# Expert weights in a one-core decoder layer: two places on chip for the down chunks, and first loads placed earlier

### What is the reference?

```python
h = rms_norm(x, norm); p = h @ w_in                 # all projections, and three gates
x = x + (sum(sigmoid(gate[n]) * (o[n] @ w_branch[n]) for n in range(3))) @ w_out
logits = rms_norm(x, norm_ffn) @ w_router + b_router
top_val, top_e = top_k(logits, 4); p = softmax(top_val)
for e in range(32):                                 # tokens that chose e, weighted by p
    gate, up = split(x_e @ w_gate_up[e] + b_gate_up[e])      # 1024 x 2048
    gate = minimum(gate, 7); up = clip(up, -7, 7)
    x_e += p * (((up + 1) * gate * sigmoid(1.702 * gate)) @ w_down[e] + b_down[e])   # 1024 x 1024
y = rms_norm(x, norm_final)
```

### Which lines change?

The four down chunks get a second home in the arena, in parts that the earlier stages no longer use, and even and odd experts take the two homes in turn; some small tiles move to make room. Down of expert v is now loaded right after gate and up of expert v. The first loads (gate and up of expert 0, down of experts 0 and 1) no longer all wait for the end of the output projection: each is issued at the step of the merge after which its place is free. A slot of the earlier ring that held gate weights is given back when the gate's product is done rather than the branch's. The loops of SyncE and TensorE over the experts handle two experts in a round.

```diff
-        Sw = area(M0 + 8960, 3, P)
-        SwT = area(M0 + 9344, 3 * P)
-        brow = area(M0 + 9728, FF)
+        Sw = area(Z0 + 7680, 3, P)
+        SwT = area(Z0 + 8064, 3 * P)
+        brow = area(Z0, FF)
...
+        down_at = (tuple((KD + j) * 2048 for j in range(DN)), (HT0, Z0 + 3136, Z0 + 5184, OT0))
...
-                        first = old[0] == "g" and old[-1] == "0"
                         nth = MERGE_ORDER.index(int(old[1] if old[0] == "g" else old[2]))
-                        sp.wait_ge(S("br_ps"), KD * nth + (4 if first else KD))
+                        if old[0] == "g":
+                            sp.wait_ge(S("gate_ps"), KD * nth + (4 if old[-1] == "0" else KD))
+                        else:
+                            sp.wait_ge(S("br_ps"), KD * nth + KD)
...
+            def up_chunk(v, e, j):
+                sp.wait_ge(S("gu_free"), v * KD + (j + 1))
+                sp.dma_start(ring[:, j, :], w_gate_up[0, bass.DynSlice(e, 1), j * P:(j + 1) * P, :]
+                             .rearrange("o p n -> (o p) n")).then_inc(S(f"up{j}_loaded"), 16)
...
+            def load_gate_up(v, e):
+                for j in range(KD):
+                    up_chunk(v, e, j)
+                expert_biases(v, e)
+
+            def down_chunk(free, e, home, j):
+                sp.wait_ge(S("dn_free"), free * DN + (j + 1))
+                r0 = j * 2 * P
+                sp.dma_start(area(down_at[home][j], 2, D),
+                             w_down[0, bass.DynSlice(e, 1), r0:r0 + 2 * P, :]
+                             .rearrange("o (c p) n -> p (o c) n", p=P)).then_inc(S(f"down{home}{j}_loaded"), 16)
+
+            def load_down(v, e, home):
                 for j in range(DN):
+                    down_chunk(v - 1, e, home, j)
...
-            sp.wait_ge(S("x1_ps"), KD)
-            sp.wait_ge(S("pool_stored"), 16 * 7)
...
-                load_gate_up(v0, 0)
-                load_down(v0, 0)
+                sp.wait_ge(S("gate_ps"), 24)
+                up_chunk(v0, 0, 5)
+                down_chunk(v0, 1, 1, 0)
+                sp.wait_ge(*after("xrT_ps", KD))
+                down_chunk(v0, 1, 1, 1)
+                sp.wait_ge(S("pool_stored"), 16 * 7)
+                down_chunk(v0, 0, 0, 1)
+                down_chunk(v0, 0, 0, 2)
+                sp.wait_ge(S("merge_step"), 17)
+                down_chunk(v0, 1, 1, 2)
+                sp.wait_ge(S("br_ps"), 24)
+                for j in (2, 3, 4):
+                    up_chunk(v0, 0, j)
+                sp.wait_ge(S("x1_ps"), 4)
+                for j in (6, 7):
+                    up_chunk(v0, 0, j)
+                sp.wait_ge(S("x1_ps"), KD)
+                expert_biases(v0, 0)
+                for j in (0, 1):
+                    up_chunk(v0, 0, j)
+                down_chunk(v0, 0, 0, 0)
+                down_chunk(v0, 0, 0, 3)
+                down_chunk(v0, 1, 1, 3)
                 sp.wait_ge(*after("passes_known", 1))
                 sp.reg_load(passes, npass[0:1, 0:1])
                 load_gate_up(v0 + 1, 1)
-                with sp.Fori(0, NE - 2) as e:
-                    v = sp.snap(q * NE + e)
-                    e1, e2 = sp.snap(e + 1), sp.snap(e + 2)
-                    load_gate_up(v + 2, e2)
-                    load_down(v + 1, e1)
-                load_down(v0 + (NE - 1), NE - 1)
+                with sp.Fori(0, NE // 2 - 2) as e2:
+                    for u in range(2):
+                        v, e = sp.snap(q * NE + e2 * 2 + (u + 2)), sp.snap(e2 * 2 + (u + 2))
+                        load_gate_up(v, e)
+                        load_down(v, e, u)
+                for u in range(2):
+                    load_gate_up(v0 + (NE - 2 + u), NE - 2 + u)
+                for u in range(2):
+                    load_down(v0 + (NE - 2 + u), NE - 2 + u, u)
...
-                with pe.Fori(0, NE - 1) as e:
-                    v, g = pe.snap(q * NE + e), pe.snap(q * (NE + 1) + e)
+
+                def expert(v, g, home, turns):
                     transpose_act(v)
                     gate_up(v + 1, g + 1,
                             {1: lambda: spread(v), 5: lambda: (pe.wait_ge(S("y_added"), v * 4 + 4), transpose_choice(v)),
                              6: lambda: gather(g + 2, v + 1)})
                     transpose_tokens(g + 2)
-                    down(v)
+                    down(v, home, turns)
+
+                with pe.Fori(0, NE // 2 - 1) as e2:
+                    for u in range(2):
+                        expert(pe.snap(q * NE + e2 * 2 + u), pe.snap(q * (NE + 1) + e2 * 2 + u), u, pe.snap(q * (NE // 2) + e2 + 1))
+                expert(pe.snap(q * NE + (NE - 2)), pe.snap(q * (NE + 1) + (NE - 2)), 0, pe.snap(q * (NE // 2) + NE // 2))
```

More of the change, by code:

```diff
@@ L289, in program @@
         Sg = area(M0 + 8768, 3, SLOTS)
-        Sw = area(M0 + 8960, 3, P)
-        SwT = area(M0 + 9344, 3 * P)
-        brow = area(M0 + 9728, FF)
+        Sw = area(Z0 + 7680, 3, P)
+        SwT = area(Z0 + 8064, 3 * P)
+        brow = area(Z0, FF)
         sq = area(M0 + 5184, 2, NT)
         yout = area(M0, 3, 1024)
-        gfin = area(M0 + 12368, 1024)
-        assert M0 + 13392 <= Z0, (M0 + 13392, Z0)
+        gfin = area(M0 + 13136, 1024)
+        assert M0 + 14160 <= Z0 and M0 + 8960 <= HT0
+        assert HT0 + 2048 <= OT0 and OT0 + 2048 <= M0 + 13136 and Z0 + 5184 + 2048 <= PROB0
+        down_at = (tuple((KD + j) * 2048 for j in range(DN)), (HT0, Z0 + 3136, Z0 + 5184, OT0))
         bdn = area(Z0 + 10540, 256)
@@ L452, in _, with expert_biases @@
                     sp.dma_start(piece_view(name), src).then_inc(done, 16)
[L455 to L459, removed]
+            def up_chunk(v, e, j):
+                sp.wait_ge(S("gu_free"), v * KD + (j + 1))
+                sp.dma_start(ring[:, j, :], w_gate_up[0, bass.DynSlice(e, 1), j * P:(j + 1) * P, :]
+                             .rearrange("o p n -> (o p) n")).then_inc(S(f"up{j}_loaded"), 16)
+            def expert_biases(v, e):
                 sp.wait_ge(S("bias_ps"), v + 1)
@@ L463, in load_gate_up @@
                         .then_inc(S("brow_loaded"), 16)
-            def load_down(v, e):
-                for j in range(DN):
[L467 to L471, removed]
-            sp.wait_ge(S("x1_ps"), KD)
-            sp.wait_ge(S("pool_stored"), 16 * 7)
+            def load_gate_up(v, e):
[9 more added lines that the diff above has]
+            def load_down(v, e, home):
+                for j in range(DN):
+                    down_chunk(v - 1, e, home, j)
             sp.sem_inc(S("gu_free"), KD)
@@ L1628, in gate_up @@
                 for k in range(KD):
-                    pe.wait_ge(S(f"chunk{k}_loaded"), (v + 1) * 16)
+                    pe.wait_ge(S(f"up{k}_loaded"), (v + 1) * 16)
                     for gu, hf, c0 in quarters:
@@ L1651, in transpose_choice, with down @@
                 last.then_inc(S("SwT_ps"), 1)
-            def down(v, between={}):
+            def down(v, home, turns):
                 pe.wait_ge(S("actT_ready"), v + 1)
@@ L1658, in down @@
                     if k % 2 == 0:
-                        pe.wait_ge(S(f"chunk{KD + k // 2}_loaded"), (v + 1) * 16)
+                        pe.wait_ge(S(f"down{home}{k // 2}_loaded"), turns * 16)
                     for hf in range(2):
@@ L1662, in down @@
                         last = mm(bank[4][half_rows[hf], :], actT[:, k % 4, (k // 4) * SLOTS:(k // 4 + 1) * SLOTS],
-                                  ring[:, KD + k // 2, c0:c0 + HALF], k == 0, k == KD - 1)
+                                  area(down_at[home][k // 2], 2048)[:, c0:c0 + HALF], k == 0, k == KD - 1)
                     if k % 2 == 1:
                         last.then_inc(S("dn_free"), 1)
-                    if k in between:
-                        between[k]()
             def spread(v):
@@ L1712, in _ @@
                 pe.wait_ge(S("y_added"), last_v * 4 + 4)
-                down(last_v)
+                down(last_v, 1, pe.snap(q * (NE // 2) + NE // 2))
                 transpose_choice(last_v)
```

### What did one profiled run look like?

How to read it: one execution, slowest core, us unless ns; L and a number is a source line. 1 busy time by engine, 2 the same in 40 slices (tenths; PEclk the granted TensorE clock), 3 DMA queues, 4 the chain that set the end, 5 groups by cost and what they waited for, 6 DMA issues and landing times.

```text
span 1642.7 us, 24248 instructions
## 1 busy us (share of the span) xinstructions
PE 1502.3 (91%) x8890; PEld 728.8 (44%) x8890; DVE 552.9 (34%) x1200; ACT 233.5 (14%) x498; POOL 137.1 (8%) x255
## 2 busy tenths in 40 slices
PE   4996999979897889899999999999999999999997
PEld 3664666557686668233333333332332333233233
DVE  2288766602633333222222222221221222222123
ACT  2112443300110012101010100100100100101002
POOL 5200341341210000000000000000000000000000
PEclk9998999999999779899999999999999999999999
DMA  8533444465102122999999999999999999999994
GB/s 269 205 117 130 155 154 154 142 166 160 52 3 104 45 69 79 419 417 419 416 419 417 416 419 417 418 419 416 419 419 416 419 418 416 419 417 418 418 416 169
DMA packets 111179, 483.66 MB, mean 294 GB/s; under 512 B 16038, under 2 KB 17678, under 8 KB 78345
## 3 DMA queue, kind: packets, MB, share of 16 engines
q1 hardware_dynamic: 97744, 450.58, 68.5%
q0 software_dynamic: 10816, 30.39, 6.1%
q10 hardware_dynamic: 2560, 1.92, 0.4%
HBM read 478.86 MB, written 4.08 MB: 294 GB/s over the span
## 4 chain that ended last, share of the span: by engine, by line
PE 45%; SPq 20%; DMA 18%; DVE 10%; issue 5%; ACT 1%; POOLq 1%; ACTq 0%; POOL 0%; DVEq 0%
PE bank L961 41%; DMA arena<-in_w_gate_up_dram 15%; SPq L469 11%; SPq L458 7%; PE bank L964 3%; SPq L462 2%; DMA arena<-in_w_down_dram 2%; DVE arena L1863 1%; DVE top L1862 1%; POOLq L579 1%; DVE arena L1936 1%; DMA arena<-in_cache_v_dram 1%; DVE arena L1823 0%; DVE arena L1913 0%; POOL arena L580 0%
## 5 line engine op out<-in xcount | busy, mean ns | idle before, releaser
L961 PE MATMUL bank<-arena 128*64 128x512 f32 (+12 forms) x7622 | 1359.7, 456 | 83.8 <-DMA arena<-in_w_gate_up_dram 26.0
L961 PEld LDWEIGHTS bank<-arena 128*64 128x64 f32 (+7 forms) x7622 | 612.7, 153 | 742.0 <-issue 487.3
L2309 DVE TENSOR_TENSOR arena<-arena,bank 128x528 f32<-128x528 f32 x132 | 84.1, 699 | 339.1 <-PE bank L961 339.1
L964 PE MATMUL bank<-ident,arena 128*128 128x128 f32 (+6 forms) x824 | 137.9, 291 | 41.8 <-DVE svT L1774 16.8
L964 PEld LDWEIGHTS bank<-ident,arena 128*128 128x128 f32 (+6 forms) x824 | 93.6, 144 | 145.7 <-issue 94.4
L916 ACT ACTIVATE arena<-bank 128x512 f32<-128x512 f32 x33 | 19.7, 597 | 599.4 <-PE bank L961 599.4
L2295 DVE TENSOR_SCALAR arena<-bank 128x512 f32<-128x512 f32 x32 | 22.1, 692 | 198.8 <-PE bank L961 198.8
L2290 DVE COPY arena<-bank 128x264 f32<-128x264 f32 x32 | 13.9, 433 | 162.7 <-PE bank L964 162.7
L933 ACT ACTIVATE arena<-bank 128x512 f32<-128x512 f32 x32 | 19.1, 597 | 208.6 <-PE bank L961 208.6
L580 POOL DMA_DIRECT2D arena<-in_cache_k_dram x64 | 34.5, 540 | 55.4 <-issue 55.4
L580 POOL DMA_DIRECT2D arena<-in_cache_v_dram x64 | 34.5, 540 | 48.5 <-issue 45.8
(11 more groups left out here) (319 smaller groups left out, 583.2 us busy)
## 6 DMA issues: line engine op xcount, KB each, us to landing
arena<-in_w_gate_up_dram SPq DMA_DIRECT2D x256, 1024.0 KB, 20.6
arena<-in_w_down_dram SPq DMA_DIRECT2D x128, 1024.0 KB, 24.8
arena<-in_w_in_dram SPq DMA_DIRECT2D x12, 2048.0 KB, 8.5
arena<-in_cache_k_dram POOLq DMA_DIRECT2D x64, 128.0 KB, 2.3
arena<-in_cache_v_dram POOLq DMA_DIRECT2D x64, 128.0 KB, 2.3
arena<-in_w_mem_kv_dram SPq DMA_DIRECT2D x2, 2048.0 KB, 9.8
arena<-in_cache_mem_k_dram POOLq DMA_DIRECT2D x8, 512.0 KB, 8.9
arena<-in_w_branch_dram SPq DMA_DIRECT2D x2, 2048.0 KB, 10.0
```

The lines of the kernel that those rows point to most:

```text
L961: return pe.matmul(out, lhsT, rhs, start=start, stop=stop, **kw)
L964: return pe.transpose(out, in_, ident[0:m, 0:m])
L2309: ve.tensor_tensor(at, at, both(SPREAD_AT[c]), ALU.add).then_inc(S("y_added"), 1)
```

### How fast was the old version?

| what | value |
|---|---|
| median of three runs | 1644.64 us |
| profiled execution: its own time, its span | 1644.36 us, 1642.7 us |
| TensorE busy | 1502.3 us (91%) |
| VectorE busy | 552.9 us (34%) |
| ScalarE busy | 233.5 us (14%) |
| GpSimd busy | 137.1 us (8%) |
| moved by DMA | 483.66 MB, of it 450.58 MB in the queue of SyncE |
| loads of gate and up chunks | 256 of 1024 KB, median 20.6 us from issue to landing |
| loads of down chunks | 128 of 1024 KB, median 24.8 us from issue to landing |

### What was expected?

The prediction took the expert stage to be bound by its DMA stream of 384 chunks, at 2.51 us each. An earlier start of the stream gave 1644.6 - 15.4 = 1629 us, expected between 1622 and 1638 us.

### What happened to the run time?

The edit saved 0.59% of the run time.

The changed kernel takes 1635.34 us (median of six runs, 1630.57 to 1636.96), against 1644.86 us for the kernel before in the same comparison: a ratio of 0.9941, 95% interval 0.9926 to 0.9956. That is 9.5 us less, where 15.4 us were forecast. The profiled execution took 1633.67 us, its span 1632.0 us.

The account below looks back on a forecast made before the run.

Parts of the forecast that it names:

- The stream as the bound, at 2.51 us a chunk: Expert stage: the DMA stream of 384 chunks sets the pace from about 648.6 to 1613.7 us; TensorE isn't the limit.
- The lead of six chunks, 15 us: Start of the expert stage: by 712 us 31 chunks have landed, the old stream 25; six chunks are 15 us.
- The last 16 loads and the work behind them are as before: End of the expert stage: unchanged by the new order, so 15.4 us come off 1644.6 us.
- The old stream's end at 1613.7 us: Kernel before: the DMA share is full up to 14/20 of the slice 1600 to 1620 us, where the stream ends.
- Earlier merge weights, counted as nothing: Ahead of the expert stage: the merge weights coming earlier were given no effect on the time.
- The way to a slower kernel: Before expert 0: early chunks lower the clock from 1.00 to 0.7, costing 17 us, end near 1646 us; slower: 0.05.

### Why the prediction had the direction and the lead right, and the size not

**The main cause.** The change starts the weight stream some 15 us earlier relative to TensorE, and its own new order of loads takes 10 us of that back. In the new order down of expert v, which no product needs until gate and up of v+1 have been used, stands ahead of gate and up of v+1. So each gate and up chunk that TensorE waits for lies four places (4 x 2.51 us) further back in the stream. With the second home and this order, but without the early loads (the slot rule kept), the chunk that TensorE waits for last, the eighth of gate and up of expert 30 (of 0 to 31), came 10.1 us later than before and the kernel took 1648.93 us, ratio 1.0032 to the kernel before (1644.31 us); adding the early loads brought that chunk 15.3 us forward (913.7 to 898.4 us after expert 0's start). What is left is 5.2 us. Another 3.1 us come from the end, which shrinks from 73.9 to 70.8 us since TensorE waits for no load in it any more. Together these are 8.3 of the 8.4 us by which the expert stage is shorter; 2.3 us more of the profiled execution's 10.7 lie ahead of expert 0. That the time came out no further from the forecast is in part luck: these last two gains, 3.1 and 2.3 us, stood in no sum and make up for some of what the order took.

**The stream as the bound, at 2.51 us a chunk.** The forecast took the experts' 384 chunks of 1 MB as one stream that sets the pace. Right: in the changed kernel the stream was full from about 715 to 1599 us at 417 to 418 GB/s, and if 31 chunks have landed by 712 us, as forecast, the other 353 end at 1598 us at 2.51 us each. The Trainium skill, page "HBM Reference", section "Specifications (TRN2)", says that a core streaming alone reaches about 425 GB/s, bounded by its 16 DMA engines. The traces agree, with 417 to 419 GB/s over some 900 us before and after, so the stream could only be started earlier or ordered otherwise.

**The lead of six chunks, 15 us.** The forecast was that of eleven chunks loaded early six remain as a lead, since the stream must then wait for places that expert 0 gives back. Right in size: the stream stood and then followed TensorE from 660 to about 715 us, and the early loads moved the chunk that counts by 15.3 us. The 15.4 us in the sum do not quite follow from its own terms: six chunks of 2.51 us are 15.1 us, and 31 chunks against (712 - 648.6) / 2.51 = 25.3 are 14.4 us.

**"The last 16 loads and the work behind them are as before".** This is the step that failed. The prediction counted to the last chunk of the stream and took the whole lead over to the end. The last chunk lands near 1599 us, 33 us ahead of the end, and nobody waits for it: TensorE's last wait for a load ends at 1561.2 us, and the 70.8 us of work behind it set the end. The chunk that ends that wait had 364 chunks up to and with it before and has 368 now. Putting gate and up of v+1 ahead of down of v again, from expert 16 on, with both homes and the early loads kept, moved it 10.2 us forward and took the stage from 969.1 to 962.3 us (whole kernel 1625.71 us, ratio to the kernel before 0.9906, 0.9887 to 0.9926). Not all of the 10 us arrives there, as the waits for expert 31's gate and up and for down of expert 30 come back: from that chunk to the end it is 74.2 us instead of 70.8.

**The old stream's end at 1613.7 us** was read from one 20 us slice with a DMA share of 0.70, as if it were full up to one point. The slice was not filled so: the old stream stood for some 6 us near 1605 to 1612 us and ended near 1623 us.

**Earlier merge weights, counted as nothing.** Wrong by about 3 us, to the kernel's favour. Giving a gate's ring slot back at the gate's product, and nothing else, took 1640.69 us, ratio 0.9981 (0.9971 to 0.9991), with the expert stage unchanged at 977.6 us.

**The way to a slower kernel**, the early chunks pulling the clock down from 600 us on, did not come about: the granted clock was 1.00 from 600 to 640 us with the loads running under it, and from the first product of the output projection (609.8 us before, 607.5 after) to expert 0 it is 55.4 us in both.

**With the second home left out**, the early loads alone shortened the expert stage by 4.1 us; the full change shortened it by 8.4 us. So the second home, with the three more early loads that it has room for, is worth about 4 us in the order that it came with, and about 11 us (973.3 to 962.3) with the old order from expert 16 on.

### What carries over to other kernels?

In a stage bound by a stream of loads, find the load that the consumer waits for last, and count the loads that stand ahead of it in the queue, before and after: this count times the time of one load bounds what an earlier start, another buffer or another order is worth. Less arrives where another wait takes over (here 6.8 of 10.2 us). A second buffer is no gain by itself: here it ended the waits for down (14.1 us in the expert stage before), but filling it first pushed back gate and up, and the waits for these grew from 26.0 to 38.4 us. Let the order of loads follow the order of use once the lead is there; of the places for that change only expert 16 was tried.

### What did the runs show of the hardware that was not expected?

A load of 2 MB in SyncE's queue held up small ones in GpSimd's. In the kernel before, the four parts of a branch's weights went out from 350.63 us on; pages of 128 KB issued from 353 to 356 us took 9.4 us at the median to land, against 2.3 us for those issued from 335 to 350 us, and TensorE once waited 7.46 us for a page. With the slot rule alone the four parts went out at 347.75 us, 1.8 us earlier against the pages' own issues; the pages issued from 353 to 356 us took 9.1 us, and the wait was 4.35 us. The Trainium skill, page "DMA: Bandwidth & Descriptors", section "Issuing engines are not separate DMA queues", says that transfers begun by different engines run on the same 16 DMA engines and interleave. The trace agrees: in the kernel before the four parts, of 512 KB each, took 9.8 us at the median to land, and the pages beside them came late too. That the earlier issue shortens the wait was read from two traces, and why it does stays open.

Times also scatter ahead of the expert stage: of five profiles with the new slot rule TensorE began expert 0 between 659.7 and 663.2 us, and the granted clock from 540 to 600 us was 0.69 in the three later ones and 0.74 in the two earlier ones. That is why the expert stage is compared from the start of expert 0 on.
